# Latents' attention heads in pairs of steps: two steps' scores, two steps' products, then half a projection

**Trace summary.** The page is one execution under the profiler, slowest core; times in us unless marked ns, Lnnn a source line. Parts: engine busy times, 40 slices in busy tenths (PEclk is TensorE's granted clock), DMA queues, the critical chain, the costliest instruction groups (busy, mean ns, idle before and its releaser), DMA issues.

```text
span 3234.2 us, 70728 instructions; the slowest of 8 cores (3216.8 to 3234.2 us)
## 1 busy us (share of the span) xinstructions
PE 2966.7 (92%) x26768; PEld 1769.0 (55%) x26768; DVE 1622.4 (50%) x4057; ACT 1995.5 (62%) x2676; POOL 330.3 (10%) x512
## 2 busy tenths in 40 slices
PE   3989999998899999999999998999998879899796
PEld 3545666544566664456666454566655645556464
DVE  2345655444455635265554525555445353635445
ACT  3537778652787784367888444788856544545453
POOL 0112000001400000130000011200000101010100
PEclk7999999999999999999999999999999989999898
DMA  9422221414211132402223240211017756555451
GB/s 209 60 39 26 26 26 28 68 27 72 39 17 21 17 53 41 72 15 26 26 26 54 41 71 3 23 13 16 15 53 155 113 66 93 86 70 96 42 98 58
DMA packets 285354, 169.83 MB, mean 53 GB/s; under 512 B 168544, under 2 KB 276320, under 8 KB 282976
## 3 DMA queue, kind: packets, MB, share of 16 engines
q0 software_dynamic: 228544, 99.11, 26.4%
q1 hardware_dynamic: 56480, 66.20, 6.6%
HBM read 230.81 MB, written 33.55 MB: 82 GB/s over the span
## 4 chain that ended last, share of the span: by engine, by line
PE 78%; ACT 8%; DVE 5%; issue 5%; DMA 2%; POOL 1%; SPq 1%; DVEq 0%; ACTq 0%; POOLq 0%
PE ps L637 34%; PE ps L1012 18%; PE ps L975 12%; PE ps L898 11%; ACT arena L1156 6%; DVE arena L1564 1%; DMA arena<-dfts 1%; DVE mixT L1564 1%; ACT arena L1160 1%; POOL arena L2130 1%; DMA wblk<-w_in 1%; DVE arena L1577 1%; PE ps L697 1%; DVE xT L1564 1%; PE ps L939 1%
## 5 line engine op out<-in xcount | busy, mean ns | idle before, releaser
L1156 ACT ACTIVATE arena<-ps 128x1024 bf16<-128x1024 f32 (+2 forms) x1430 | 1350.8, 1024 | 363.6 <-PE ps L975 332.5
L1012 PE MATMUL ps<-arena 128*128 128x129 bf16 (+1 forms) x11232 | 829.1, 219 | 46.9 <-ACT arena L1156 19.7
L1012 PEld LDWEIGHTS ps<-arena 128*128 128x128 bf16 x11232 | 617.9, 98 | 368.1 <-issue 364.8
L975 PE MATMUL ps<-arena 64*128 64x512 bf16 (+3 forms) x3168 | 527.5, 362 | 56.6 <-ACT arena L1156 26.8
L1564 DVE TENSOR_TENSOR arena<-arena 128x512 f32<-128x512 bf16 (+2 forms) x594 | 408.9, 692 | 123.8 <-ACT arena L1156 46.9
L898 PE MATMUL ps<-hT,wblk 128*128 128x512 bf16 x1536 | 382.0, 390 | 0.0
L1577 DVE COPY arena<-ps 128x387 f32<-128x387 f32 (+4 forms) x344 | 157.7, 502 | 391.4 <-PE ps L1012 336.5
L637 PE MATMUL ps<-hT,wblk 128*128 128x512 bf16 x1280 | 286.5, 386 | 26.8 <-DMA wblk<-w_in 13.2
L975 PEld LDWEIGHTS ps<-arena 64*128 64x128 bf16 x3168 | 141.0, 93 | 262.7 <-issue 176.2
L637 PE MATMUL ps<-wblk,hT 128*128 128x128 bf16 (+1 forms) x3584 | 275.4, 235 | 1.3 <-ACT ABm L1156 0.7
L1577 DVE CAST arena<-ps 128x512 bf16<-128x512 f32 x176 | 121.7, 691 | 293.3 <-PE ps L898 155.9
(11 more groups left out here) (129 smaller groups left out, 2538.8 us busy)
## 6 DMA issues: line engine op xcount, KB each, us to landing
wblk<-w_ada POOLq DMA_DIRECT2D x24, 1024.0 KB, 10.2
wblk<-w_in POOLq DMA_DIRECT2D x76, 256.0 KB, 6.8
arena<-dfts SPq DMA_DIRECT2D x16, 1024.0 KB, 7.8
wblk<-w_in POOLq DMA_DIRECT2D x12, 1024.0 KB, 10.2
wblk<-w_out POOLq DMA_DIRECT2D x10, 1024.0 KB, 9.5
arena<-xs SPq DMA_DIRECT2D x16, 512.0 KB, 9.7
mixT<-w_in POOLq DMA_DIRECT2D x20, 256.0 KB, 6.6
ys<-arena SPq DMA_DIRECT2D x8, 512.0 KB, 8.5
```

What stands on the lines that cost most here:

```text
L975: mm = pe.e.matmul(out=M.psum.ap[:, b0 + lane, col:col + n * 128], lhsT=KT[rows, j * 128:(j + 1) * 128], rhs=QT[rows, s.q0 + qt0 * 128:s.q ...
L1012: mm = pe.e.matmul(out=acc, lhsT=et[:, lane, col + t * 128:col + (t + 1) * 128], rhs=vv, start=bank not in begun, stop=s.last, skip_group_ ...
L1156: return act.e.activation(**kw).then_inc(M.act_wrote.up(name), 1)
```

**Old kernel.**

| | us |
|---|---|
| Time of the profiled execution | 3235.23 |
| Its span on the slowest core | 3234.2 |
| Spans of all eight cores | 3216.8 to 3234.2 |
| TensorE matmuls busy | 2966.7 (92%) |
| ScalarE busy | 1995.5 (62%) |
| VectorE busy | 1622.4 (50%) |
| GpSimd busy | 330.3 (10%) |

**Computes.**

```python
def diff_attention(q, k, v, lam):          # 4 heads, q/k pairs of 64, values of 128
    ...
    def one(qblk):
        s = jnp.einsum('bqhcd,bkhcd->bhcqk', qblk, k).astype(jnp.float32) * scale
        p = jax.nn.softmax(s, axis=-1)
        w = p[:, :, 0] - lam * p[:, :, 1]
        return jnp.einsum('bhqk,bkhd->bqhd', w.astype(v.dtype), v)
...
def mixer_layer(x, shift, scale, gate, ...):   # 4 layers, for context and latents
    h = rms_norm(x, norm_g) * (1.0 + scale) + shift
    proj = h @ w_in                        # q, k, v of the heads, window heads, Fourier input, gate z
    ...
    oa = diff_attention(apply_rope(qa, cos_a, sin_a), k_all, v_all, lam)   # latents: own and context keys
    ob = banded_sink_attention(...)
    oa = (rms_norm(oa, diff_g) * (1.0 - lam_init)).reshape(b, s, A_WIDTH)
    oc = fourier_mix(uc, w_f)
    mix = jnp.concatenate([oa, ob, oc], axis=-1) * jax.nn.silu(z)
    return x + gate * (mix @ w_out), new_ctx
```

**Modification.** For the latents' heads, scores of steps i + 2 and i + 3 are now both issued at every even step i, ahead of the products of i; at the odd step no scores are issued, so its products follow those of step i, and units stand behind them. The q, k and v projections of heads 1 to 3 are cut into two halves (four of the eight matmuls of a q or k, two of the four token tiles of a v), each at an odd place. The pieces of VectorE's work on a finished block (ratio, join, square) are set 0, 2 and 5 steps behind its last step, and its norm and transposes two steps later. The transposes of the window heads, the context keys and one modulation unit move to odd places too.

```diff
--- before.py
+++ after.py
@@ -296,18 +296,17 @@
         turns, tail = [], []
         for s in self.steps:
             if s.last:
-                pieces = (("ratio", "join", "square") if self.sample else (None, "square")) if s.h < 4 else ("sink",)
-                for n, piece in enumerate(pieces):
-                    if piece is None:
-                        continue
+                pieces = (((0, "ratio"), (2, "join"), (5, "square")) if self.sample else ((1, "square"),)) if s.h < 4 else (
+                    (0, "sink"),)
+                for n, piece in pieces:
                     at = s.i + n
                     if at < len(self.steps):
                         self.steps[at].sums.append((s, piece))
                     else:
                         tail.append((at, (piece, s.i, 0)))
             if s.last and s.h < 4:
-                turns.append((s.i + (12 if self.sample else 4), ("ta",) + s.job))
-                later = s.i + (9 if self.sample else 3)
+                turns.append((s.i + (14 if self.sample else 4), ("ta",) + s.job))
+                later = s.i + (11 if self.sample else 3)
                 if later < len(self.steps):
                     self.steps[later].rstd.append(("rstd",) + s.job)
                 else:
@@ -354,15 +353,15 @@
 
 
             at = {}
-            for b, places in enumerate(((5, 9, 17), (3, 8, 17), (3, 8, 17), (1, 5, 9))):
+            for b, places in enumerate(((5, 7, 9, 11, 15, 17), (1, 3, 5, 7, 15, 17), (1, 3, 5, 7, 15, 17), (1, 3, 5, 7, 9, 11))):
                 parts = [(u,) + p for u in (("q", h, b), ("k", h, b), ("v", h, b)) for p in self.parts_of(u)]
                 for place, part in zip(places, parts):
                     at.setdefault(base + 18 * b + place, []).append(part)
-            at.setdefault(base + 54 + 14, []).append((("ck", h, 0), 0, 1, 1))
+            at.setdefault(base + 18 + 11, []).append((("ck", h, 0), 0, 1, 1))
             return at
 
         def place_mods(units, base):
-            return {base + p: [(u, 0, 4, 4)] for p, u in zip((71,) if len(units) == 1 else (17, 35, 53, 62), units)}
+            return {base + p: [(u, 0, 4, 4)] for p, u in zip((71,) if len(units) == 1 else (17, 35, 53, 61), units)}
 
         done = []
         mods = [("mod", n, 0) for n in self.mods]
@@ -375,7 +374,7 @@
             at.update(place_mods(mods[4:], nw + 3 * nd))
             for t, u in turns:
                 if u not in [d[1] for d in done] and t < len(self.steps):
-                    t -= u[0] == "tb"
+                    t -= u[0] == "tb" and t % 2 == 0
                     at.setdefault(t, []).append((u, 0, 1, 1))
             for i in sorted(at):
                 for part in at[i]:
@@ -388,7 +387,7 @@
                     if t[0] == s.i:
                         put(s, (t[1], 0, 1, 1))
         for s in self.steps[1:]:
-            if self.sample and s.h < SIDE and any(p[0][0] in ("q", "k", "v", "mod") for p in self.steps[s.i - 1].parts):
+            if self.sample and s.h < SIDE and s.i % 2 == 0:
                 s.scores_to = s.i + self.ahead + 2
         self.tail = [u for t, u in sorted(tail + [t for t in turns if t[0] >= len(self.steps)])]
 
@@ -409,6 +408,8 @@
 
     def parts_of(self, u):
 
+        if self.sample and 0 < u[1] < SIDE and u[0] in ("q", "k", "v"):
+            return [(0, 1, 2), (1, 2, 2)]
         if self.sample and u[1] == 0:
             if u[0] in ("q", "k"):
                 return [(0, 3, 8), (3, 6, 8), (6, 8, 8)]
```

**Predicted.** ScalarE's exponential and TensorE were taken to bound the first three latents' heads alternately, the exponential the fourth. Idle time falling from 16.7 to 15.4 us in twelve heads saves 16 us: 3235 to about 3219 us; predicted 3218 us, range 3180 to 3250 us.

**After the run.** Run time went up by 2.0%.

The changed kernel is slower. It took 3309.63, 3304.71 and 3301.28 us, the kernel before 3237.47 and 3235.99 us: the ratio on record is 1.0203, with a 95% interval of 1.0189 to 1.0217. It became slower by about 2%.

The account below looks back on a forecast made before the run.

Parts of the forecast that it names:

- The forecast of no change beyond 2%: Whole kernel: within 2% of the time before, chance 0.84; faster by over 2% 0.10, slower by over 2% 0.06.
- bound by the exponential and stays: Latents' fourth head, 72 steps without projections: ScalarE's exponential bounds it, so its time does not change.
- Pairs without a half at 1.86 us: Latents' heads, two steps without a projection: they follow ScalarE's back-to-back exponentials, 0.93 us each, 1.86 us for two.
- 0.27 us at four places a head: First half behind a stretch without projections: second scores waited for the exponential, about 0.27 us more; four clusters add 1.1 us.
- Pairs with a half at 2.43 us: First three heads: scores 0.54, products 0.92, half 0.97 us on TensorE; 0.57 us over ScalarE's 1.86 us, 24 times, 13.7 us.
- The gain of the halves, 1.3 us a head, 16 us in all: First three latents' heads: ScalarE's idle time falls from 16.7 to 15.4 us a head, in twelve heads over the layers.
- The strongest way to slower: VectorE must empty a unit's PSUM bank before the next unit's first half; 0.7 us waits at eight of twelve units give 3286 us.

**Why the prediction was wrong.**

The main cause of the measured outcome is that the change issues two steps' scores together also at steps behind which no projection stands. A step's products then stand, in TensorE's order, behind scores that wait for the next exponential. With three SBUF tiles for the exponentials, a later exponential waits in turn for these products to be done with its tile. This closes a ring of waits of 2.22 us for two steps, which took about 1.82 us before. With the old order of scores put back in one line, and all else of the change kept, the kernel went from 1.0203 to 0.9957 of the time before.

- **The forecast of no change beyond 2%, 3218 us, at most 3250 us.** Wrong: about 3305 us, 2.0% slower, outside the range.
- **The fourth head, "bound by the exponential and stays".** This is the step that failed. It took the exponential's own pace for the bound in any order of the other engine's work. In place of 69.3 to 70.2 us this head took 79.9 to 82.3 us, 44.7 us more in four layers, about two thirds of the loss. With pairs taken out of the fourth head alone it fell back to 70.6 to 71.2 us, and the kernel to 1.0078.
- **Pairs without a half at 1.86 us.** The same mistake in the first three heads: such pairs took 2.2 to 2.3 us in most cases. (The pace itself was read a little too slow: a row of eight exponentials, 7.44 us, was divided by eight, where from start to start they are mostly 0.90 to 0.92 us apart.) In the sum the idle time of ScalarE was counted only behind halves and modulation. Of the wait of scores for the exponential it held 0.27 us at four places a head; in the fourth head that wait is 0.49 us in most pairs. The wait of an exponential for its SBUF tile was put at nothing, without a reason. The profile after has 70.2 us of it, in 246 waits. With a fourth tile it was 0.9 us, and the kernel 1.0055.
- **Pairs with a half at 2.43 us.** Right: 2.42 us.
- **The gain of the halves, 1.3 us a head, 16 us in all.** It came out near this once the pairing is off: with halves, the new places and the old order of scores, the second and third heads took mostly 84.3 to 84.9 us where they had taken 85.7 to 86.3 us, and the kernel was 0.43% (about 14 us) faster than before the change. The halves and the new places were not measured apart there. With the pairs kept and the projections whole again the kernel took 1.0494 of the time before, so halves do help. Inside the change this gain was buried.
- **The strongest way to slower, VectorE emptying the projections' bank too late.** The direction came out, the reason didn't. The q and k projections show no idle time at all ahead of them in the page after (0.0 us), and VectorE's cast takes the same 0.69 us. The line with the v projections waited for VectorE's emptying of a transpose 11.2 us in the whole span, 6.0 us before, and the kernel with the old order of scores, which is faster than both, has 13.9 us of it. And the fourth head, which has no projections, lost most.

Of the pairing's cost, about 79 us against the same kernel without it, the fourth tile gave back about 48 us. The rest is read from the trace of the kernel with four tiles as a second ring, of about 3.91 us for four steps, which took about 3.62 us before: scores that wait for an exponential, two steps' products behind them, the next scores behind these, and the next two exponentials. It wasn't tried by itself: to break it is to put scores between the two steps' products, which undoes the pair, and the kernel with the old order does that and has neither ring. So that the second ring is all of the rest is not shown.

One thing that pairing does bring is real. Scores and products of two steps together take TensorE 0.54 + 0.92 us; in the old order, one by one, a step takes 0.88 us from scores to scores (556.94 to 557.82), so 1.76 us for two. The Trainium skill, "TensorEngine Tiling (Array Packing)", section "Key Properties", says that a change of tiling mode, here from 64-row scores to 128-row products, drains TensorE. The trace after is in line with it: from the scores' start to the products' it is 0.33 us for one step's scores (557.83 to 558.16) and 0.54 us for two steps' (443.11 to 443.65), so the second pair of scores adds only 0.21 us, and 0.12 us stay that do not grow with the scores. But in pairs without a projection that saves TensorE's time where TensorE waits for ScalarE, and so nothing.

**What to carry to other kernels.**

Before two engines' work is put in larger groups, follow each buffer round: which instruction frees it, what stands ahead of that one in its engine's order, and what that one waits for. Go on until the chain is back at the same place of the pattern, add up the ring, and divide it by the steps it spans. Where the result is above the pace of the engine that bounds, the ring is the bound, though every engine shows idle time. Group only where an engine has slack to fill, here behind a projection, and keep the fine interleaving elsewhere; and when one buffer is added and only part of the loss returns, look for the next ring too.

**What was not expected of the hardware.**

Three handovers between the engines are large parts of the rings. From the end of an exponential to the start of the scores that it releases it took 0.14 to 0.15 us. From the start of two steps' scores to the start of the first exponential that they release it took 0.49 us (443.11 to 443.60). From the start of a step's products to the start of the exponential that they release it was 0.72 us (558.16 to 558.88), though the eight matmuls themselves fill only about two thirds of that: 16 of them took 0.92 us up to the next unit, so 0.46 us for eight, and about 0.26 us more until ScalarE began.
